# Eight slots of two projection chunks moved in among the first modulation weights; twelve low-part subtractions moved to GpSimd

### Which function is being tuned?

```
m = silu(cvec) @ ada_w + ada_b              # 2048 -> 12288, 24 chunks of 512 columns
sh1, sc1, g1, sh2, sc2, g2 = split(m, 6)    # chunks 0..3 are sh1, 4..7 are sc1
h = rmsnorm(x, norm1_g) * (1 + sc1) + sh1   # two token sets of 128 rows
q, k, v, z, xbc, dt_raw, gates = split(h @ w_in)
...                                         # attention, scans, gates, output projection
x = x + g2 * peer(rmsnorm(x) * (1 + sc2) + sh2)
```

### Which lines change?

- The spine: modulation chunks 5, 6 and 7 have one slot of q0 behind their first slot and one of k0 behind their third (quarters 0 to 2). Chunk 8 runs alone, and the last slots of q0 and k0 stand among those of chunk 9. v0 is then paired with chunk 10 as before. The number of slots is the same, and from v0 on the list is the same.
- Each of the first eight slots of q0 and k0 waits only for the quarter of h that it reads.
- The last quarter's modulation moves from the end of the eighth modulation chunk into the ninth; the turned inputs use one pair of banks for all four quarters (6 and 7) in place of two pairs, and the modulation rows accumulate in banks 4 and 5.
- GpSimd makes `w_lo` of the halves 3 and 7 of the modulation chunks 1, 5, 2, 6, 3, 7 (12 halves), VectorE the others.

The diff's core:

```diff
--- before.py
+++ after.py
@@ -69,8 +69,15 @@
 
     for q in range(4):
         alone("ada", q)
-        alone("ada", 4 + q)
-    for j in range(4):
+        if q:
+            seq.extend((("ada", 4 + q, 0), ("q", 0, q - 1), ("ada", 4 + q, 1), ("ada", 4 + q, 2), ("k", 0, q - 1),
+                        ("ada", 4 + q, 3)))
+        else:
+            alone("ada", 4)
+    alone("ada", 8)
+    seq.extend((("q", 0, 3), ("ada", 9, 0), ("ada", 9, 1), ("k", 0, 3), ("ada", 9, 2), ("ada", 9, 3)))
+    paired("v", 0, 10)
+    for j in range(1, 4):
         for n, kind in enumerate(("q", "k", "v")):
             paired(kind, j, 8 + 3 * j + n)
     alone("dt", 0, 1)
@@ -105,6 +112,9 @@
     LAST[(_kind, _j)] = _n
 ADA_ORDER = [0, 4, 1, 5, 2, 6, 3, 7] + list(range(8, 24))
 WINDOWS = GROUPS + 1
+
+LO_POOL = [n for n, (kind, j, h) in enumerate(HALF) if kind == "ada" and j < 8 and h % 4 == 3 and n >= 2 * HALVES]
+DVE_LO = [len([m for m in range(n + 1) if m not in LO_POOL]) for n in range(N_HALVES)]
 
 
 def accumulators():
@@ -318,6 +328,7 @@
         raw_full = [sem(f"raw_full{n}") for n in range(SLOTS)]
         hi_done = sem("hi_done")
         lo_done = sem("lo_done")
+        lo_pool = sem("lo_pool")
         split_used = sem("split_used")
         evac_a = sem("evac_a")
         evac_v = sem("evac_v")
@@ -440,8 +451,8 @@
 
         place = {0: (1, 0), 1: (1, 48), 2: (2, 0), 3: (2, 48), 4: (3, 0), "bias": (3, 48)}
         ada_no = {a_: i for i, a_ in enumerate(ADA_ORDER)}
-        ada_bank = lambda i: psum[i % 2] if i < 8 else psum[4]
-        turn_spot = lambda i: psum[2 + i % 2][:, 0:8] if i < 8 else psum[4][:, 0:8]
+        ada_bank = lambda i: psum[4 + i % 2] if i < 8 else psum[4]
+        turn_spot = lambda i: ada_bank(i)[:, 0:8]
         turned_rows = [i for i in range(24) if i < 8 or ADA_ORDER[i] in range(12, 20)]
         saved_rows = [i for i in range(24) if i not in turned_rows]
 
@@ -452,7 +463,10 @@
             for n in range(len(SPINE)):
                 if n >= SLOTS:
                     sp.wait_ge(hi_done, 2 * (n - SLOTS) + 2)
-                    sp.wait_ge(lo_done, 2 * (n - SLOTS) + 2)
+                    last = 2 * (n - SLOTS) + 1
+                    sp.wait_ge(lo_done, DVE_LO[last])
+                    if last + 1 - DVE_LO[last]:
+                        sp.wait_ge(lo_pool, last + 1 - DVE_LO[last])
                 sp.dma_start(raw[:, n % SLOTS, :], a["tiles"][n]).then_inc(raw_full[n % SLOTS], 16)
 
             sp.wait_ge(x2_ready, 4)
@@ -515,6 +529,12 @@
                 select(w[:, :, WIN_COLS:], [[0, 2], [-1, edge]], ALU.is_ge, NEG, WIN_COLS // 2 - 1 - WIN_COLS, 1)
             for n in range(3):
                 select(comb_b[:], [[-1 if n < 2 else 0, NS], [0, P]], ALU.not_equal, 1.0, -2 * n, 1)
+
+            for n in LO_POOL:
+                pool.wait_ge(hi_done, n + 1)
+                pool.wait_ge(split_used, n - RING + 1)
+                pool.tensor_tensor(w_lo[:, n % RING], raw[:, n // 2 % SLOTS, (n % 2) * 2 * CH:(n % 2 + 1) * 2 * CH],
+                                   w_hi[:, n % RING].bitcast(F32), ALU.subtract).then_inc(lo_pool, 1)
 
             pool.wait_ge(nt_lo, 4)
             pool.dma_start(kc_f[:], a["kc_t"]).then_inc(cache_in, 16)
@@ -828,12 +848,10 @@
                         act.wait_ge(sumsq, NS)
                         act.activation(small[:, 2:4], small[:, 0:2], ACT.Sqrt, bias=EPS, scale=1.0 / D) \
                             .then_inc(rms_done, 1)
-                    if i < 8 and i % 2 == 0 and i >= 2 and h == 4:
+                    if i <= 8 and i % 2 == 0 and i >= 2 and h == 4:
                         modulated_hi(0, i // 2 - 1)
                     if h == 7:
                         ada_copy(i)
-                        if i == 7:
-                            modulated_hi(0, 3)
                 elif kind in ("q", "k") and h == 7:
                     bank = done(kind, j)
                     if j >= 2:
@@ -1018,6 +1036,8 @@
             mark, link = steps_of(dve, dve_chain)
 
             def split(n):
+                if n in LO_POOL:
+                    return
                 dve.wait_ge(hi_done, n + 1)
                 if n >= RING:
                     dve.wait_ge(split_used, n - RING + 1)
@@ -1058,7 +1078,7 @@
                 for k in range(4):
                     for s in range(NS):
                         b = 4 * q + k
-                        bank = psum[4 + 2 * (q % 2) + k // 2]
+                        bank = psum[4 + 2 * (q % 2 if norm else 1) + k // 2]
                         at_ = (k % 2) * T + s * P
                         ins = dve.tensor_scalar(mod_tmp[:, q % 2, k, s * P:(s + 1) * P], bank[:, at_:at_ + P],
                                                 scale_f[:, norm, b, s:s + 1], mod_f[:, 3 * KT * norm + b, s:s + 1],
@@ -1352,20 +1372,15 @@
                     i = ada_no[j]
                     if i == 0 and h == 4:
                         diagonals(0, 2)
-                    if 0 < i < 8 and h == 2:
+                    if 0 < i <= 8 and h == 2:
                         mod_sum(i - 1)
-                    if i < 8 and i % 2 == 0 and i >= 2:
+                    if i <= 8 and i % 2 == 0 and i >= 2:
                         q = i // 2 - 1
                         if h == 3:
                             scale_of(0, 4 * q, 4)
                             modulate(0, q)
                         elif h == 5:
                             modulated_lo(0, q)
-                    if i == 7 and h == 7:
-                        mod_sum(7)
-                        scale_of(0, 12, 4)
-                        modulate(0, 3)
-                        modulated_lo(0, 3)
                 elif kind in ("q", "k") and h == 7:
                     bank = done(kind, j)
                     if j >= 2:
@@ -1463,7 +1478,7 @@
                             .then_inc(evac_v, 1)
                 if kind in ("q", "k", "v") and h == 0 and 8 + 3 * j + "qkv".index(kind) - 1 in turned_rows[8:]:
                     mod_sum(8 + 3 * j + "qkv".index(kind) - 1)
-                if kind == "k" and j == 0 and 1 <= h < 5:
+                if kind == "v" and j == 0 and 1 <= h < 5:
                     bias_sum(h - 1)
 
             at_half = [0]
@@ -1629,12 +1644,11 @@
                 i = ada_no[j]
                 hi, lo = tiles(n)
                 if h == 0:
-                    if 2 <= i < 8:
-                        pe.wait_ge(ada_row, i - 1)
-                    elif i >= 8:
-                        pe.wait_ge(ada_row, i)
-                        if i - 1 in turned_rows:
-                            pe.wait_ge(mod_ready, turned_rows.index(i - 1) + 1)
+                    last = i - 2 if i <= 8 else i - 1
+                    if last >= 0:
+                        pe.wait_ge(ada_row, last + 1)
+                        if last in turned_rows:
+                            pe.wait_ge(mod_ready, turned_rows.index(last) + 1)
                     if i == 0:
                         pe.wait_ge(c_ready, 1)
                     if i == 20:
@@ -1659,13 +1673,15 @@
                 ins.then_inc(ada_turn, 1)
 
             def norm_turn(norm, q, x):
-                if q >= 2:
+                if norm == 0 and q:
+                    pe.wait_ge(nt_mod, q)
+                elif q >= 2:
                     pe.wait_ge(nt_mod, 4 * norm + q - 1)
                 pe.wait_ge(diag_done, norm + 1)
                 for k in range(4):
                     for s in range(NS):
                         at_ = (k % 2) * T + s * P
-                        ins = pe.matmul(psum[4 + 2 * (q % 2) + k // 2][:, at_:at_ + P],
+                        ins = pe.matmul(psum[4 + 2 * (q % 2 if norm else 1) + k // 2][:, at_:at_ + P],
                                         x[:, s, (4 * q + k) * P:(4 * q + k + 1) * P], diag[:, s], start=True, stop=True)
                 ins.then_inc(nt_full, 1)
 
@@ -1842,8 +1858,8 @@
                         pe.wait_ge(evac_a, ACT_DUE[c - 2])
                         if DVE_DUE[c - 2]:
                             pe.wait_ge(evac_v, DVE_DUE[c - 2])
-                    elif c == 0:
-                        pe.wait_ge(nt_lo, 4)
+                if kind in ("q", "k") and j == 0 and h % 2 == 0:
+                    pe.wait_ge(nt_lo, h // 2 + 1)
                 if h == 0 and (kind == "z" and j or kind == "gates" and j == 1):
                     pe.wait_ge(ssd_wy, j if kind == "z" else GROUPS)
                 if h == 0 and j == 0 and kind == "nap":
@@ -1891,14 +1907,10 @@
 
                 if kind == "ada":
                     i = ada_no[j]
-                    if 0 < i < 8 and h == 1:
+                    if 0 < i <= 8 and h == 1:
                         ada_turned(i - 1)
-                    if i == 1 and h in (1, 3):
-                        norm_turn(0, h // 2, x_t)
-                    if i in (3, 5) and h == 1:
-                        norm_turn(0, (i + 1) // 2, x_t)
-                    if i == 7 and h == 7:
-                        ada_turned(7)
```

(7 more changed lines are left out.)

### Where does the old version spend its time?

The page is one execution under the profiler, slowest core; times in us unless marked ns, Lnnn a source line. Parts: engine busy times, 40 slices in busy tenths (PEclk is TensorE's granted clock), DMA queues, the critical chain, the costliest instruction groups (busy, mean ns, idle before and its releaser), DMA issues.

```text
span 3265.8 us, 40596 instructions
## 1 busy us (share of the span) xinstructions
PE 2480.3 (76%) x15686; PEld 2181.0 (67%) x15686; DVE 2431.6 (74%) x3265; ACT 1328.5 (41%) x1853; POOL 980.4 (30%) x689
## 2 busy tenths in 40 slices
PE   7899999999999998999999850000022259998997
PEld 2588888988888887899997850000022148886886
DVE  6767666876667664644554799999999988896885
ACT  6555554544554454533334320000133175342333
POOL 0000000111111100000000012588888836675660
PEclk9899999999999999999999975555555569998999
DMA  8877776544444348776554357999999959997894
GB/s 328 307 286 265 260 267 223 177 168 149 142 154 162 136 148 313 297 268 229 199 196 171 120 213 247 346 422 422 422 421 422 422 179 329 374 354 263 308 371 137
DMA packets 148970, 866.74 MB, mean 265 GB/s; under 512 B 17825, under 2 KB 30129, under 8 KB 70561
## 3 DMA queue, kind: packets, MB, share of 16 engines
q1 hardware_dynamic: 67690, 447.29, 37.5%
q0 software_dynamic: 70992, 406.04, 32.3%
q10 hardware_dynamic: 10096, 10.82, 0.9%
HBM read 836.75 MB, written 27.33 MB: 265 GB/s over the span
## 4 chain that ended last, share of the span: by engine, by line
PE 64%; POOL 14%; DVE 9%; issue 6%; DMA 5%; ACT 3%; SPq 0%; DVEq 0%; ACTq 0%
PE bank L1622 31%; POOL u_ring L624 14%; PE bank L1977 10%; PE bank L1608 9%; PE bank L1645 4%; DMA v_got<-in_v_rest,expert 2%; DVE u_ring L1498 2%; PE bank L1960 2%; DMA raw<-in_tiles 1%; PE bank L1768 1%; PE bank L1769 1%; DVE w_lo L1024 1%; PE bank L1731 1%; PE bank L1732 1%; DMA v_raw<-in_v_dense 1%
## 5 line engine op out<-in xcount | busy, mean ns | idle before, releaser
L1024 DVE TENSOR_TENSOR w_lo<-raw,w_hi 128x1024 fp32r<-128x1024 f32 x674 | 826.3, 1246 | 625.5 <-ACT w_hi L664 614.8
L664 ACT ACTIVATE w_hi<-raw 128x1024 fp32r<-128x1024 f32 x674 | 697.8, 1056 | 801.1 <-PE bank L1622 531.3
L624 POOL DMA_INDIRECT u_ring<-in_peer_u,expert x256 | 507.1, 1981 | 402.2 <-PE bank L1622 212.7
L1622 PE MATMUL bank<-h_lo,w_hi 128*128 128x256 f32 x2048 | 591.2, 289 | 18.4 <-DVE w_lo L1024 9.4
L1498 DVE CUSTOM_DVE_ANT_0 u_ring<-u_ring,h_t 128x2048 f32<-128x2048 f32 x256 | 577.8, 2284 | 17.1 <-DMA u_ring<-in_peer_u,expert 15.8
L1622 PE MATMUL bank<-h_hi,w_hi 128*128 128x256 f32 x2048 | 583.0, 285 | 0.0
L1622 PE MATMUL bank<-h_hi,w_lo 128*128 128x256 f32 x2048 | 582.8, 285 | 0.0
L1622 PEld LDWEIGHTS bank<-h_lo,w_hi 128*128 128x128 f32 x2048 | 395.2, 193 | 26.8 <-ACT gate_buf L891 7.6
L631 POOL DMA_INDIRECT v_got<-in_v_rest,expert x256 | 342.2, 1337 | 225.0 <-DVE peer_g L1527 178.6
L1622 PEld LDWEIGHTS bank<-h_hi,w_lo 128*128 128x128 f32 x2048 | 395.3, 193 | 1.9
L1622 PEld LDWEIGHTS bank<-h_hi,w_hi 128*128 128x128 f32 x2048 | 394.7, 193 | 0.0
(11 more groups left out here) (294 smaller groups left out, 4777.2 us busy)
## 6 DMA issues: line engine op xcount, KB each, us to landing
raw<-in_tiles SPq DMA_DIRECT2D x337, 1024.0 KB, 4.9
v_raw<-in_v_dense SPq DMA_DIRECT2D x128, 660.0 KB, 7.0
s_t<-in_states POOLq DMA_DIRECT2D x8, 512.0 KB, 5.4
y_hi_rows<-y_hi_e POOLq DMA_DIRECT2D x16, 256.0 KB, 4.5
y_lo_rows<-y_lo_e POOLq DMA_DIRECT2D x16, 256.0 KB, 4.6
gate_rows<-gate_buf ACTq DMA_DIRECT2D x8, 512.0 KB, 2.8
y_hi<-y_hi_rows POOLq DMA_DIRECT2D x1, 4096.0 KB, 26.8
y_lo<-y_lo_rows POOLq DMA_DIRECT2D x1, 4096.0 KB, 17.0
```

The lines of the kernel that those rows point to most:

```text
L624: pool.indirect_dma_start(u_ring[s][:, e % U_RING], None, a["peer_u"][0], bass.IndirectOffsetOnAxis(ap=expert[:, s, k:k + 1], axis=0)).the ...
L664: act.activation(w_hi[:, n % RING], raw[:, slot % SLOTS, (n % 2) * 2 * CH:(n % 2 + 1) * 2 * CH], ACT.Copy) \
L1024: dve.tensor_tensor(w_lo[:, n % RING], raw[:, n // 2 % SLOTS, (n % 2) * 2 * CH:(n % 2 + 1) * 2 * CH], w_hi[:, n % RING].bitcast(F32), ALU. ...
L1622: ins = pe.matmul(spot if x.shape[1] == KT else spot.rearrange("p (s t) -> p s t", s=NS), w[:, col], moving, start=start and k == 0 and m ...
```

### How long did it take before?

| window, us | TensorE busy, us | VectorE busy | ScalarE busy | granted clock | GB/s |
|---|---|---|---|---|---|
| 0 to 20 | 8.29 | 7.31 | 9.15 | 1.00 | 366 |
| 20 to 40 | 15.95 | 12.12 | 14.47 | 0.83 | 330 |
| 40 to 60 | 15.64 | 17.77 | 14.77 | 0.91 | 271 |
| 60 to 80 | 17.09 | 16.96 | 12.86 | 1.00 | 359 |
| 100 to 120 | 15.73 | 18.79 | 13.82 | 0.91 | 329 |
| 120 to 140 | 12.70 | 11.39 | 7.84 | 0.74 | 310 |
| 160 to 180 | 20.00 | 15.23 | 12.14 | 1.00 | 265 |
| 300 to 330 (30 us) | 30.00 | 20.86 | 17.40 | 1.00 | 268 |

### What was expected?

Before v0 no engine was full; TensorE (30.4 us), weight stream (29) and VectorE (25) gave periods of 32.5 us. From 50.5 us, three periods reach 148, plus 24 puts v0 at 172, 21 us earlier: 3247 us, range 3230 to 3263.

### Faster or slower?

Change in run time: +0.52%.

The changed kernel took 3280.15 us, the median of six runs (3273.91 to 3287.48); the kernel before took 3262.43 us beside it (3261.20 to 3269.25). The ratio is 1.0052, with a 95% interval of 1.0037 to 1.0066: slower by half a per cent, where 21 us faster was forecast. The profiled execution took 3286.78 us, with a span of 3285.0 us; it is among the slower of the six.

The account below looks back on a forecast made before the run.

Parts of the forecast that it names:

- v0 at 172 us: End of the modulation stage: three periods bring the fourth modulation to 148 us, 24 us more bring v0, 21 us earlier.
- The first modulation stays at 50.5 us: Start of the modulation stage: the change leaves the time of the first modulation at 50.5 us.
- GpSimd's subtraction takes 2.2 us and the ring hides most of it: Modulation chunks: GpSimd's subtraction is longer than VectorE's, but only one half in four is GpSimd's; 2.2 us, mostly hidden.
- VectorE loses four of twenty subtractions and keeps 25 us: Each ten-slot period: VectorE gives up four of twenty subtractions of about 1.24 us and keeps some 25 us.
- A period of ten slots takes 32.5 us: Between modulations of two quarters: TensorE 30.4 us with turns, VectorE some 25, weight stream 29; taken as 32.5 us.
- From the fourth modulation to v0 it takes 24 us: End of the modulation stage: the remaining six modulation slots, two projection slots and a turn take 24 us.
- The wait for all quarters goes: End of the modulation stage: the change removes the wait for all quarters; with six projection slots moved earlier, v0 starts 21 us earlier.
- A fuller TensorE holds its clock: Modulation stage: with under three times as much TensorE work, the clock should rather hold than stay at 0.66.
- the feared 0.66: Modulation stage: clock stays at 0.66, period 46 us, v0 at 212 us, kernel about 3287 us; slower overall had chance 0.07.
- What v0 starts earlier or later comes off the end: From v0 on: work is unchanged and bound by TensorE, so v0's 21 us earlier start should come off the end.

### Why was the prediction wrong?

**Main cause: GpSimd's subtractions stop VectorE's.** In the changed kernel a VectorE subtraction of 1.22 us took 3.42 us when GpSimd ran one of 2.36 us beside it. With GpSimd's twelve subtractions alone (GpSimd's part), in the old order of slots, v0, the first projection chunk after the changed stretch, started at 208.62 us against 192.83, 15.8 us later. In the new order it started at 205.77 us with GpSimd's part and at 190.38 without (the order alone), 15.4 us. With GpSimd doing as much work on unrelated memory, awaited by nobody, it started at 206.86 us. GpSimd's part thus brings more than the whole delay of 12.9 us at v0, of a measured loss of 17.7 us; in the old order it alone made the kernel 1.0054 times as long, the whole change 1.0052.

The Trainium skill has this in "SBUF — State Buffer", section "SBUF: two separate sides": a VectorE operation with two SBUF inputs and a GpSimd operation that reads SBUF want the same pair of ports, and whichever starts first keeps it for its whole instruction. By that rule, the traces agree: GpSimd at 131.15, VectorE at 131.17, and VectorE's last 1.08 us follow GpSimd's end, near the 1.22 us that it takes alone. The kernel before has a meeting of this kind too, VectorE's line first and GpSimd's below it:

```profile
903.30 2.58 DVE L1024 TENSOR_TENSOR w_lo<-raw,w_hi 128x1024 fp32r<-128x1024 f32 x1 [2.50 <-ACT w_hi L664]
```

```profile
902.89 1.90 POOL L556 TENSOR_TENSOR m_s<-up_st,da_t 128x1024 f32<-128x1024 f32 x1
```

Not all of the 15.4 us in the new order is VectorE standing still. In the chain of waits 9.1 us are longer waits that run through VectorE: 2.4 ahead of the first projection slots and 3.3 in each of the next two periods. Another 6.0 us are TensorE's own work at the lower clock: three stretches without a wait took 85.0 us in place of 79.0. What brings that clock is not shown. It does not need a GpSimd subtraction: with the twelve low parts made by no engine, the same stretches took 87.8 us and v0 started at 198.3 us. But the meeting of the two engines is enough for the delay without that relief of VectorE, as the run with GpSimd working for nobody shows.

**The gain that was forecast was lost in the order itself.** The forecast had v0 at 172 us, and it came at 205.8. Of these 34 us GpSimd's part is 15.4. The other 18.4 are there with the order alone (190.4 us): three periods of 37.3 us in place of 32.5 make 14.3, and the last stretch up to v0, 29.7 us in place of 24, makes 5.7, less 1.6 for a first modulation that came earlier.

Point by point:

- *The first modulation stays at 50.5 us.* The number held, 50.97 us, but in part by luck: GpSimd's part had pushed it back, and with the order alone it came at 48.89.
- *GpSimd's subtraction takes 2.2 us and the ring hides most of it.* The size was near (2.36 us at least, 2.66 on average), and TensorE's matmuls waited only 0.9 us for GpSimd in the changed kernel. But the step asked what GpSimd's part does to TensorE, and put at nothing what it does to VectorE; GpSimd's part measured 15.4 us at v0. This is the step whose failure made the loss. The trace of before had the price: near 903 us, in the lines above, a VectorE subtraction took 2.58 us while GpSimd multiplied for a mask.
- *VectorE loses four of twenty subtractions and keeps 25 us.* Wrong: up to 192 us the 78 subtractions left to it averaged 1363 ns instead of 1220, 11 us more, and the long ones stood just ahead of the modulation. Even the relief was worth nothing: with the twelve low parts not made by anyone, the waiting stretch of a period shrank from 11.0 to 10.8 us.
- *A period of ten slots takes 32.5 us, as TensorE's 30.4, VectorE's 25 and the stream's 29 lie close together.* Wrong, and this took away the gain. It let the three run side by side. With GpSimd's part taken out a period was 37.3 us on average: about 26 us of TensorE's work in one piece and 11 us of a chain of ScalarE, VectorE and TensorE around the modulation. With two thirds of the early projection work left out, the period fell to 31.0 us: 6.3 of the 7.7 us taken out came off. Added to the old period of 27.3 us, two slots of 5.76 us make 38.8, near what was measured.
- *From the fourth modulation to v0 it takes 24 us.* Too short: 29.7 us with GpSimd's part taken out, 30.1 in the changed kernel.
- *The wait for all quarters goes.* It did, but the order alone brought v0 only 2.4 us forward, where 21 were forecast.
- *A fuller TensorE holds its clock.* It did with the order alone, where from 50 to 190 us the granted clock was 0.90, against 0.89 before. In the changed kernel it was 0.84, lower, though far from the feared 0.66. In the second period the work stretch took 29.4 us in place of 26.9. That is 2.4 of the 5.7 us by which GpSimd's part lengthened that period (43.7 against 38.0); the waiting stretch, 14.4 against 11.0, is the other 3.3. What sets off a half-clock stretch is not shown: eight extra matmuls ahead of each long wait left the work stretch at 29.7 us.
- *What v0 starts earlier or later comes off the end.* Held to within some us only: 12.9 us at v0 were 15.6 at the table stage and 17.7 in the medians. With the order alone v0 was 2.4 us earlier and the median 6.6 us later. These few us are not explained.

### What carries over to other kernels?

Before work moves from VectorE to GpSimd, look in the trace for a place where both already run and read VectorE's durations there: a stall inside an instruction is counted as busy, and shows only as a longer one (here 3.42 us for 1.22). In this kernel the engines took turns where they were forecast to overlap. Where two engines trade short pieces through a ring of a few buffers and one of them also has a chain of waits to serve, add their times too before you take the larger: here a share of about 75% on each did not mean that they overlapped. And undo each half of a two-part change by itself: here one half moved v0 by 2.4 us only, and the other carried the loss.

### What did the runs show of the hardware that was not expected?

- VectorE and GpSimd, both subtracting 128x1024 float32 from SBUF, ran one after the other: 1.22 us became 3.38 to 3.44 us when they started together, on shared tiles and on separate ones. GpSimd suffers too: with VectorE ahead of it, its 2.36 us were 3.44 (at 86.60 us of the run where it worked for nobody).
- Less work for VectorE (the twelve low parts made by nobody) made v0 later than the order alone, 198.3 against 190.4 us. The waits were nearly the same, but more of TensorE's work fell on a granted clock of 0.5: 0.85 against 0.90 from 50 to 190 us.
- Eight idle matmuls, 2.02 us, in each of the two longest waits of a period raised the granted clock from 0.84 to 0.88 and left v0 4.8 us later.
